# The ends of sixteen experts, loaded into TensorE's registers by one instruction

**Trace summary.** How to read it: one execution, slowest core, us unless ns; L and a number is a source line. 1 busy time by engine, 2 the same in 40 slices (tenths; PEclk the granted TensorE clock), 3 DMA queues, 4 the chain that set the end, 5 groups by cost and what they waited for, 6 DMA issues and landing times.

```text
span 2044.8 us, 50163 instructions
## 1 busy us (share of the span) xinstructions
PE 1905.0 (93%) x19832; PEld 1150.0 (56%) x19832; DVE 1183.9 (58%) x2132; ACT 481.6 (24%) x1016; POOL 300.8 (15%) x460
## 2 busy tenths in 40 slices
PE   6999999999999978999999699999899589999993
PEld 3444444445666645777777487655445456666661
DVE  3547600368889964333334589999995433333336
ACT  3101000356777840000000140000535000000002
POOL 0001030000000012222222310000001122222233
PEclk8999999799999988999999899999999699999997
DMA  9557520100440088777985913033106899874457
GB/s 395 228 206 281 213 63 0 42 11 11 165 165 11 12 324 314 290 276 255 352 327 202 361 43 109 21 107 107 50 0 235 285 405 407 307 270 175 174 179 265
DMA packets 122589, 390.93 MB, mean 191 GB/s; under 512 B 23776, under 2 KB 44896, under 8 KB 118240
## 3 DMA queue, kind: packets, MB, share of 16 engines
q1 hardware_dynamic: 72720, 303.48, 38.9%
q0 software_dynamic: 21712, 66.46, 9.1%
q10 hardware_dynamic: 28032, 19.17, 3.1%
HBM read 336.80 MB, written 47.49 MB: 188 GB/s over the span
## 4 chain that ended last, share of the span: by engine, by line
PE 76%; DVE 17%; DMA 4%; issue 1%; ACT 1%; SPq 1%; ACTq 0%; POOL 0%; DVEq 0%; POOLq 0%
PE ps L1732 24%; PE ps L1742 12%; DVE kv L1438 11%; PE ps L1558 10%; PE ps L1669 5%; PE ps L1613 5%; PE ps L1627 4%; PE ps L1863 4%; PE ps L1640 4%; PE ps L1652 4%; DMA kv<-in_w_ada 2%; PE ps L1777 1%; PE ps L1535 1%; DMA kv<-in_w_gate_up 1%; DVE pbuf L1085 1%
## 5 line engine op out<-in xcount | busy, mean ns | idle before, releaser
L1732 PE MATMUL ps<-kv,hT 128*32 128x256 f32 x5504 | 387.7, 381 | 5.3 <-DMA kv<-in_w_gate_up 5.3
L1732 PEld LDWEIGHTS ps<-kv,hT 128*32 128x32 f32 x5504 | 226.9, 110 | 82.1 <-issue 8.0
L1438 DVE SCALAR_TENSOR_TENSOR kv<-kv,cols 128x640 f32<-128x640 f32 (+1 forms) x330 | 265.0, 803 | 11.1
L1295 DVE TENSOR_TENSOR hT<-hT,modc 128x256 f32<-128x256 f32 x146 | 62.1, 425 | 302.9 <-PE ps L1732 302.8
L1558 PE MATMUL ps<-hT,ring 128*128 128x512 f32 x512 | 224.3, 599 | 1.2 <-DVE hT L1065 1.2
L805 ACT ACTIVATE hT<-ps 128x128 f32<-128x128 f32 x146 | 40.6, 278 | 747.8 <-PE ps L1732 747.8
L1791 PE MATMUL ps<-hT,ring 128*128 128x320 f32 (+1 forms) x704 | 205.7, 452 | 0.0
L1098 DVE TENSOR_TENSOR_SCAN pbuf<-hT 128x128 f32<-128x128 f32 (+7 forms) x128 | 173.2, 1353 | 47.3 <-ACT hT L747 46.9
L1791 PEld LDWEIGHTS ps<-hT,ring 128*128 128x128 f32 x704 | 132.7, 190 | 69.1 <-issue 2.4
L1558 PEld LDWEIGHTS ps<-hT,ring 128*128 128x128 f32 x512 | 97.6, 192 | 125.8 <-issue 123.9
L1732 PE MATMUL ps<-ring,hT 128*32 128x256 f32 x2560 | 150.8, 388 | 13.0 <-DVE hT L1295 11.4
(11 more groups left out here) (284 smaller groups left out, 2412.3 us busy)
## 6 DMA issues: line engine op xcount, KB each, us to landing
kv<-in_w_gate_up SPq DMA_DIRECT2D x136, 512.0 KB
kv<-in_w_ada SPq DMA_DIRECT2D x20, 2048.0 KB, 7.8
ring<-in_w_gate_up SPq DMA_DIRECT2D x80, 512.0 KB
kv<-in_w_down SPq DMA_DIRECT2D x48, 512.0 KB
ring<-in_w_down SPq DMA_DIRECT2D x40, 512.0 KB
hT<-in_w_gate_up SPq DMA_DIRECT2D x40, 512.0 KB
expert_rows<-hT ACTq DMA_DIRECT2D x584, 32.0 KB
ring<-in_w_in SPq DMA_DIRECT2D x32, 512.0 KB, 6.2
```

The lines of the kernel that those rows point to most:

```text
L1438: ins = V.scalar_tensor_tensor(new, old, w_dw_c[:, c, k:k + 1], new, ALU.mult, ALU.add)
L1732: ins = mm(bank(0)[UNIT * q:UNIT * (q + 1), 0:2 * P], xT[:, c, :], wset[s][q // 2][:, 512 * c + 256 * (q % 2):512 * c + 256 * (q % 2) + 25 ...
```

**Timings so far.**

| | us |
|---|---|
| median of 3 runs | 2038.99 (2036.3 to 2039.76) |
| the profiled execution | 2046.61, its span 2044.8 |
| TensorE matmuls, busy | 1905.0 (93% of the span) |
| VectorE, busy | 1183.9 (58%) |
| ScalarE, busy | 481.6 (24%) |
| GpSimd, busy | 300.8 (15%) |
| table of slots (line 1720), both layers, 256 matmuls | idle before it 32.4, ended by "issue" |

**Computes.**

```python
def moe_ffn(h, w_router, b_router, w_gate, w_up, w_down):
    ...
    idx, wts = route(hf, w_router, b_router)          # top 2 of 16 experts for each of 1024 tokens
    flat_e = idx.reshape(-1)
    ...
    counts = jax.ops.segment_sum(jnp.ones((TK,), jnp.int32), flat_e, num_segments=N_EXPERTS)
    padded = (counts + EXPERT_BLOCK - 1) // EXPERT_BLOCK * EXPERT_BLOCK
    pad_end = jnp.cumsum(padded)
    ...
    row_tok = jnp.full((n_rows,), T, jnp.int32).at[dest].set(flat_tok[order])
    ...
    def expert_block(args):
        xe, e = args
        return (jax.nn.silu(xe @ w_gate[e]) * (xe @ w_up[e])) @ w_down[e]
    yb = lax.map(expert_block, (xb, blk_e)).reshape(n_rows, D)
    y = jnp.zeros((T + 1, D), yb.dtype).at[row_tok].add(yb * row_w[:, None].astype(yb.dtype))
    return y[:T].reshape(B, S, D)
```

**Patch.** TensorE's sixteen single `value_load` of the ends, eight ahead of the table of slots and eight behind it, give way to one call for all sixteen ahead of the table. The lower bound declared for every end becomes `MINBLK` (2) in place of `MINBLK * (e + 1)`; the upper bound stays. The loops and waits that use the registers stay.

```diff
                 mm(bank(5)[:, 0:P], ones[:, :], route_run[:, :, 0:TT].rearrange("p e t -> p t e"), start=False,
                    stop=True).then_inc(counted[l], 1)
 
-                def load_ends(experts):
-                    return [pe.value_load(bounds[0:1, e + 1:e + 2], min_val=MINBLK * (e + 1), max_val=MAXBLK)
-                            for e in experts]
-
                 pe.wait_ge(bounds_made[l], 1)
-                ends = load_ends(range(E // 2))
+                _, ends = nc.values_load_multi_w_load_instructions(bounds[0:1, 1:E + 1], engines=(mybir.EngineType.PE,),
+                                                                   min_val=MINBLK, max_val=MAXBLK)
                 for k, low in enumerate((low_row, low_tile)):
                     pe.wait_ge(hot_made[l], k + 1)
                     for n in range(2 * TT):
...
                 ins.then_inc(table_summed[l], 1)
-                ends += load_ends(range(E // 2, E))
 
                 def gate_up(b, s, first_unit=False):
                     pe.wait_ge(xT_kept[l], b + 1)
```

**Estimate beforehand.** A serial routing chain, once in each of two layers, was taken to bound the kernel. Starting the table 2.3 + 2.1 = 4.4 us earlier would give 2034.6 us; taking 3.6 us of it gave 2035.4 us, range 2032.4 to 2040.6.

**After the run.** The kernel needs nearly the same time, 0.34% more.

| | before | after |
|---|---|---|
| median, us (13 runs each) | 2036.88 | 2044.65 |
| lowest to highest, us | 2035.36 to 2041.89 | 2041.19 to 2049.38 |
| ratio after / before | | 1.0034, 95% interval 1.0025 to 1.0043 |

The change makes the kernel slower by 0.34%, which is 0.0034 x 2036.88 = 6.9 us (5.1 to 8.8 us by the interval; the two medians stand 7.8 us apart). The prediction was 2035.4 us.

What follows compares the result with a forecast made beforehand.

Steps and rivals of the forecast that it cites:

- What bounds the stretch: Before the table, both layers: eight single loads, not operands, hold TensorE, 2.3 us late in layer 0, 2.1 in layer 1.
- serial routing chain: Once per layer: VectorE writes ends and one-hot operands, TensorE sums the table, then rows are gathered, turned, sent to first expert.
- The loads behind the table are free: Eight loads behind the table cost nothing: TensorE waits anyway for VectorE's first block, starting 0.15 us after it.
- The price of the one instruction: Ahead of the table: load with checks must end within 3.19 us, under 0.2 us per register; 3.6 us gain taken.
- The way to slower that was named: Ahead of the table: sixteen registers at 0.69 us each, 5.5 us more per layer, 2050 us; chance of slower 0.14.

**Why the prediction was wrong.**

The main cause: loading and checking the ends costs TensorE's sequencer 0.54 us for each register even when one instruction loads them all, and the change puts all sixteen, 8.77 us in place of eight single loads' 5.49 us, ahead of the table of slots, where VectorE's first operand is ready 3.19 us after the ends. The half that it moved had been free behind the table. The table starts 3.28 us later in layer 0 and 3.29 us in layer 1, 6.6 us in all; 6.9 us (5.1 to 8.8) were measured.

From the end of VectorE's write of the ends, us, layer 0 / layer 1; the last column is the change in the timed runs against the kernel before, with its 95% interval:

| what stands ahead of the table | table starts | first block starts | sum of the first block's shifts, both layers | measured |
|---|---|---|---|---|
| eight single loads with checks (before) | 5.49 / 5.29 | 13.85 / 13.81 | | |
| one load of sixteen with checks (after) | 8.77 / 8.58 | 17.21 / 17.13 | +6.7 | +6.9 (5.1 to 8.8) |
| one load of sixteen, checks behind the table | 4.08 / 3.93 | 12.43 / 12.48 | -2.8 | -2.2 (-4.5 to 0) |
| one load of eight with checks, the same again behind | 4.61 / 4.39 | 12.98 / 12.93 | -1.8 | -1.2 (-3.3 to +0.8) |
| sixteen single loads with checks | 10.69 / 10.48 | 19.06 / 19.01 | +10.4 | +10.8 (7.5 to 14.3) |
| two loads of sixteen, all checks behind | 7.99 / 7.79 | 19.46 / 19.27 | +11.1 | +12.0 (one execution) |

Point by point:

- **What bounds the stretch: right.** The prediction said that the serial routing chain sets the time and that the eight single loads, not the operands, hold the table. Both held: in both rows whose interval is clear of zero, the shift of the first block reached the end of the kernel. No run got as far as the operands, though: the earliest table started 3.93 us after the ends, held by a load of 3.83 us.
- **The loads behind the table are free: right, but it was counted on the wrong side.** With eight registers loaded behind the table, TensorE's first block still followed VectorE at once: in the kernel before, the last check behind the table starts at 777.5 us, and VectorE's block is ready at 778.41 us. So moving that half to the front could save nothing there, and could only add its own price to the chain.
- **The price of the one instruction: wrong, and this step failed.** The prediction asked for under 0.2 us for each register, said that at 0.34 us the gain is gone, and then took most of the gain. So its sum treated the 0.69 us of a single load mainly as a price of the instruction, paid once in the new form; no row that it gave shows that. The runs show a price of the register: 0.24 us to fetch it, in a load of one, eight or sixteen alike to within 0.06 us (300, 1942 and 3906 ns), and 0.29 us for its two check instructions, which the new form keeps. Only 0.13 us for each load instruction goes away. 0.24 + 0.29 = 0.53 us times sixteen is 8.5 us, not the 3.19 us that the operands allow.
- **The way to slower that was named: the right one, but sized too high.** It said sixteen registers one by one at the full 0.69 us, 5.5 us more in each layer, 2050 us. That is what sixteen single loads ahead of the table do (2048.83 us); the one instruction took 3.3 us more in each layer. The prediction gave slower a chance of only 0.14.
- **What could have been read beforehand.** The sequencer's rows of the kernel before showed a load of one register at 300 ns and its checks at 146 and 18 ns, 464 ns of the 0.69 us. The checks alone, sixteen times 0.164 us, are 2.6 us; only 0.6 us of the 3.19 us would have been left for fetching sixteen registers.

The Trainium skill, page "Perfetto Trace Analysis", section on sequencer-only instructions, says that the profiler shows only the execution of such an instruction and neither its fetch and decode nor what follows; that fits the 0.2 us by which a single load's 0.69 us exceed its three rows, though no run here shows what fills the gap.

**What to carry to other kernels.**

In these runs register loads were priced mostly by the register (0.53 us with its checks) and little by the instruction (0.13 us): before moving such loads, read the rows of the sequencer for the load and for each check, and multiply. What counts is on which side of a wait each register stands: here the checks alone, moved behind the table, turned a loss of 6.9 us into a first block that starts 1.4 us (layer 0) and 1.3 us (layer 1) earlier than in the kernel before; the time fell by 2.2 us (0 to 4.5). Work that hides behind another engine is free until it is moved in front of it, and only while it is shorter than that engine's work: with two sets of checks behind the table, 9.1 us of them, the first block had to wait for the checks.

**What the runs showed of the hardware that was not expected.**

A load of many registers by one instruction is nearly serial: 1942 ns for eight and 3906 ns for sixteen consecutive values in SBUF, and its checks did not start until the whole load was done (the load started at 762.3 us, the first check at 766.5 us). A checked register costs more in checks (0.29 us from one pair to the next, of which the rows show 0.164 us) than in the fetch (0.24 us).
